# Cache copies of the first attention stage moved from SyncE's queue to ScalarE's, and the bias tables regrouped, in a hybrid attention decoder step

### What does this kernel compute?

```python
def diff_attention(q, k, v, q_pos, k_pos, lam, slopes):
    d = q.shape[-1]
    scores = jnp.einsum('bqhcd,bkhcd->bhcqk', q, k) * (d ** -0.5)
    rel = q_pos[:, None] - k_pos[None, :]
    scores = scores - slopes[:, None, None, None] * rel.astype(jnp.float32)
    p, _ = softmax_with_lse(scores, rel >= 0)
    a = p[:, :, 0] - lam * p[:, :, 1]
    return jnp.einsum('bhqk,bkhe->bqhe', a, v)
...
        # per group g of the other branch: the window buffer of the samples, moved on by the new rows
            k_ext = jnp.concatenate([buf[:, :, 0], ka[:, :, g]], axis=1)
            v_ext = jnp.concatenate([buf[:, :, 1], va[:, :, g]], axis=1)
            ...
            total = k_ext.shape[1]
            keep = min(win, total)
            new_s[g].append(jnp.stack([k_ext[:, total - keep:], v_ext[:, total - keep:]], axis=2).astype(a_caches[g].dtype))
```

### Which lines change?

The five copies of the first attention stage are issued by ScalarE instead of SyncE, at the head of ScalarE's part of that stage and behind waits for the first two tables. The loads of the first two tables are moved out of the last tile of the v block into the same function as the other two, which SyncE reaches after that block's last stores.

```diff
                     if kind == "v" and G == 0 and i == NT:
-                        sp.wait_ge(lo_done, first_chunk[4])
-                        table_b(0)
-                        table_b(1)
...
-            def table_b(h):
-                sp.dma_start(tB[:, h % 2, :], c_bias_b[h]).then_inc(btab if h % 2 == 0 else btab2, 16)
-
             def tables(G):
                 if G == 0:
-                    for j in range(len(COPY_AT)):
-                        copy_cache(sp, len(COPY_AT) + j)
-                    for h in range(2, B_HEADS):
-                        sp.wait_ge(bs, 16 + 16 * (h - 1))
-                        table_b(h)
+                    sp.wait_ge(lo_done, first_chunk[4])
+                    for h in range(B_HEADS):
+                        if h >= 2:
+                            sp.wait_ge(bs, 16 + 16 * (h - 1))
+                        sp.dma_start(tB[:, h % 2, :], c_bias_b[h])\
+                            .then_inc(btab if h % 2 == 0 else btab2, 16)
...
             def attention_b():
+                act.wait_ge(btab, 16)
+                act.wait_ge(btab2, 16)
+                for j in range(len(COPY_AT)):
+                    copy_cache(len(COPY_AT) + j)
                 act.sem_inc(be, 16)
                 act.sem_inc(bm, 12)
                 act.sem_inc(bo, 8)
```

More of the change, by code:

```diff
@@ L623, in wait_reg @@
             eng.nop(nofuse=True)
[L625 to L632, removed]
         block = ctx.enter_context(nc.Block())
@@ L695, in block_io @@
                                     .then_inc(k_out[kk % 3], 16)
-                    if kind == "v" and G == 0 and i == NT:
-                        sp.wait_ge(lo_done, first_chunk[4])
-                        table_b(0)
-                        table_b(1)
                     if kind == "v" and G and i == 5:
@@ L1110, in _, with copy_cache @@
         def _(act):
+            def copy_cache(j):
+                b, part = divmod(j, len(COPY_PARTS))
+                g, r0, rows, piece = COPY_PARTS[part]
+                dst = na_s[g][0, b, r0:r0 + rows].rearrange("s v h e -> (s v h e)")
+                src = ca[g][0, b, r0 + DEC_T:r0 + rows + DEC_T].rearrange("s v h e -> (s v h e)")
+                act.dma_start(dst.rearrange("(a m x) -> a m x", a=16, x=piece),
+                              src.rearrange("(a m x) -> a m x", a=16, x=piece)).then_inc(copies, 16)
             def input_hi(i, half):
@@ L1188, in block_ @@
                     if u and u != 2 and i in COPY_AT and len(COPY_AT) * (u - 1) + COPY_AT.index(i) < N_COPIES:
-                        copy_cache(act, len(COPY_AT) * (u - 1) + COPY_AT.index(i))
+                        copy_cache(len(COPY_AT) * (u - 1) + COPY_AT.index(i))
                     if kind in "qk":
```

### Where does the old version spend its time?

How to read it: one execution, slowest core, us unless ns; L and a number is a source line. 1 busy time by engine, 2 the same in 40 slices (tenths; PEclk the granted TensorE clock), 3 DMA queues, 4 the chain that set the end, 5 groups by cost and what they waited for, 6 DMA issues and landing times.

```text
span 1807.8 us, 38062 instructions
## 1 busy us (share of the span) xinstructions
PE 1664.3 (92%) x14552; PEld 1356.7 (75%) x14552; DVE 725.9 (40%) x1766; ACT 598.0 (33%) x1393; POOL 663.8 (37%) x956
## 2 busy tenths in 40 slices
PE   6999889999999999999999889798887988889998
PEld 5788556778899999999987567575665656668787
DVE  5521566222471214522164533424334334378611
ACT  4421456322362224522163332423224233321300
POOL 4565110467434664346662130212103120266500
PEclk9999999999999999999999889898898988989999
DMA  4174710575417565366326776968668687756422
GB/s 153 54 232 144 243 36 12 186 254 193 148 42 253 187 223 188 97 206 209 106 82 209 238 264 226 319 215 297 216 234 293 213 294 245 234 183 198 137 95 80
DMA packets 172316, 336.24 MB, mean 186 GB/s; under 512 B 29873, under 2 KB 50738, under 8 KB 166002
## 3 DMA queue, kind: packets, MB, share of 16 engines
q1 hardware_dynamic: 143586, 221.68, 37.9%
q10 hardware_dynamic: 28560, 112.22, 18.0%
HBM read 294.05 MB, written 127.07 MB: 233 GB/s over the span
## 4 chain that ended last, share of the span: by engine, by line
PE 82%; issue 8%; DMA 2%; POOL 2%; DVE 2%; SPq 2%; ACT 2%; ACTq 0%; DVEq 0%; POOLq 0%
PE ps L1926 18%; PE ps L1927 17%; PE ps L1928 17%; PE ps L2123 4%; PE ps L2067 4%; PE ps L2016 3%; PE ps L2087 3%; PE ps L2165 2%; PE ps L1925 2%; PE ps L1924 2%; PE ps L2074 2%; PE ps L1895 2%; PE ps L2037 2%; PE ps L2148 1%; DMA k_in<-in_cache_a_kv 1%
## 5 line engine op out<-in xcount | busy, mean ns | idle before, releaser
L1926 PE MATMUL ps<-w_hi,hT 128*128 128x512 f32 x1168 | 485.4, 416 | 4.7 <-DVE w_lo L1443 2.4
L1927 PE MATMUL ps<-w_lo,hT 128*128 128x512 f32 x1168 | 470.1, 403 | 0.0
L1928 PE MATMUL ps<-w_hi,hT 128*128 128x512 f32 x1168 | 469.9, 402 | 0.0
L918 POOL TENSOR_TENSOR w_lo<-raw,w_hi 128x512 fp32r<-128x512 f32 x133 | 170.0, 1287 | 384.0 <-ACT w_hi L1127 383.3
L1926 PEld LDWEIGHTS ps<-w_hi,hT 128*128 128x128 f32 x1168 | 273.9, 234 | 44.1 <-issue 4.9
L1928 PEld LDWEIGHTS ps<-w_hi,hT 128*128 128x128 f32 x1168 | 273.5, 234 | 37.2
L1927 PEld LDWEIGHTS ps<-w_lo,hT 128*128 128x128 f32 x1168 | 274.2, 235 | 32.7
L1645 DVE STREAM_TRANSPOSE k_in<-k_in 128x512 f32<-128x512 f32 x232 | 151.0, 689 | 81.8 <-DMA k_in<-in_cache_b_kv 42.4
L1127 ACT ACTIVATE w_hi<-raw 128x512 fp32r<-128x512 f32 x153 | 94.7, 628 | 224.1 <-DMA raw<-in_w_in 189.5
L971 POOL TENSOR_SCALAR qz<-qT 64x128 f32<-64x128 f32 x208 | 109.3, 526 | 59.9 <-PE ps L2067 48.6
L2123 PE MATMUL ps<-k_in,q_rep 32*16 32x256 f32 (+2 forms) x5120 | 98.3, 344 | 35.4 <-issue 29.5
(11 more groups left out here) (218 smaller groups left out, 2588.1 us busy)
## 6 DMA issues: line engine op xcount, KB each, us to landing
out<-in_cache_a_kv ACTq DMA_DIRECT2D x29, 2040.0 KB, 9.3
k_in<-in_cache_b_kv SPq DMA_DIRECT2D x128, 256.0 KB, 4.4
v_in<-in_cache_b_kv SPq DMA_DIRECT2D x128, 256.0 KB, 4.9
raw<-in_w_in SPq DMA_DIRECT2D x104, 256.0 KB, 4.1
k_in<-in_cache_a_kv SPq DMA_DIRECT2D x104, 256.0 KB, 6.3
v_in<-in_cache_a_kv SPq DMA_DIRECT2D x104, 256.0 KB, 5.0
out<-in_cache_a_kv ACTq DMA_DIRECT2D x7, 2016.0 KB, 8.6
raw<-in_w_in ACTq DMA_DIRECT2D x40, 256.0 KB, 5.8
```

What stands on the lines that cost most here:

```text
L918: pool.tensor_tensor(lo, raw[:, q % 4, :], hi.bitcast(F32), ALU.subtract).then_inc(lo_done, 1)
L1926: pe.matmul(z, hi, wh, start=first, stop=False)
L1927: pe.matmul(z, hi, wl, start=False, stop=False)
L1928: return pe.matmul(z, lo, wh, start=False, stop=last)
```

### How fast was the old version?

| | |
|---|---|
| median of 3 runs | 1809.7 us (1809.2 to 1814.89) |
| profiled execution, its time and its span | 1809.7 us, 1807.8 us |
| mean granted clock of TensorE | 0.962 |
| PE busy | 1664.3 us (92%) |
| DVE, ACT, POOL busy | 725.9 (40%), 598.0 (33%), 663.8 us (37%) |
| chain that ended last | PE 82%, issue 8%, DMA, POOL, DVE, SPq, ACT 2% each |
| DMA | 336.24 MB, mean 186 GB/s |

### What did the forecast say?

The prediction took a chain of waits through TensorE, VectorE and ScalarE to bound the attention's start, and TensorE nearly all the span behind it. 1809.7 + 5.7 (ramp) + 1 (clock) = 1816.4 us, range 1812.9 to 1819.5.

### What happened to the run time?

New time over old: 1.0080, so slower.

| | before | after |
|---|---|---|
| median | 1812.38 us (1809.2 to 1814.89, 6 runs) | 1827.76 us (1821.1 to 1833.38, 6 runs) |
| ratio after to before, 95% interval | | 1.0080 (1.0059 to 1.0099) |
| profiled execution, span | 1807.8 us | 1826.1 us |
| mean granted clock | 0.962 | 0.957 |
| packets of ScalarE's DMA queue (q10) | 28560 for 112.22 MB | 21568 for 121.04 MB |

The kernel became 0.8% slower, about 15 us, where 6.7 us were forecast.

The account below looks back on a forecast made before the run.

Parts of the forecast that it names:

- the ramp: Pipeline start from the first values' projection to the two-map attention: a chain of waits, forecast to shift by 5.5 to 6 us.
- the copies themselves ... bound nothing ... their bytes are the same: Copies freed from SyncE's queue were claimed to bound nothing, as tables two and three are asked for later; no size given.
- Late tables: At the attention's start: first two table loads stand behind the value stores, so VectorE's bias add starts about 192.8, 3.7 us later.
- ScalarE's wait and its five issues: ScalarE waits for both tables (about 193.4), issues five copies (3.49 us); first exponential near 196.7 instead of 190.46, combination near 199.5.
- The ramp's loss is not won back: Behind the attention's ramp the span is nearly all TensorE's, so the ramp's loss of 5.5 to 6 us stays.
- The clock, 0 to 2 us, taken as 1: In the ramp, more waiting may make the low-clock loss (near 2 us now) earlier or longer: 0 to 2 us, 1 taken.
- The sum: Whole kernel: 1809.7 + 5.7 for the ramp + 1 for the clock = 1816.4 us.
- the base: Time of the kernel before from which the forecast started: 1809.7 us.

### Why was the prediction wrong in size and right in direction and mechanism of the ramp?

The outcome. The kernel took 1.0080 times as long (1.0059 to 1.0099), from 1812.4 to 1827.8 us. The forecast was 1816.4 us, 6.7 above the 1809.7 that it started from, with 1819.5 as its upper end. Two causes of nearly equal size make up the loss, and the prediction had one of them: the late tables with five copy issues behind them (called the moves here) cost about 6.5 us, and a changed access pattern of all 48 copies about 6 us.

**The failed step: "the copies themselves ... bound nothing ... their bytes are the same".** The prediction took the copies as unchanged but for their queue. The change also turned their access pattern from `(m a x)` to `(a m x)`. Each of the 16 slices became one contiguous run, and the run was cut into packets of 64,512 or 65,280 bytes where there had been 6,144 or 10,880; one packet took 2.8 us instead of 0.2 to 0.4. The bytes were indeed the same, and that was no argument. With this pattern alone in the kernel before, the ratio was 1.0034 (1.0014 to 1.0054), about 6 us. The loss arose in the second projection block, where the copies share the DMA engines with the weight chunks: one chunk was usable 8.3 us after its issue instead of 5.6, GpSimd's fixed order passed that on, and TensorE stood for 3.6 us at the start of the next block. Behind that wait its granted clock was 0.57 for 4 us, mostly the lower of its two levels (1.2 GHz), where it had been 1.00, which accounts for the other 1.9 us: from the last input transpose to the first scores of the attention it took 120.9 us instead of 115.4. With the whole change it took 122.1, with a wait of 3.7 us and clocks of 0.52 and 0.62 over 8 us. The prediction had no low clock there.

**That it is the length of the packets is shown.** With packets of 65,280 bytes at the old, interleaved places the same stretch took 120.2 us and the kernel 1.0034 times as long (1.0013 to 1.0055). With the new, contiguous places in packets of 10,880 bytes it took 116.2 us, and the kernel 0.9994 times (0.9977 to 1.0011). Packets of 43,520 bytes gave 116.6 us, with a wait of TensorE of 0.9 us and no low clock.

**How the long packets make the chunk late.** The trace of the whole change shows the order of events. SyncE's issue of the chunk ran from 129.25 to 134.95 us instead of taking 0.45 us. Of SyncE's queue, only 122 data packets moved in that time, and the store issued just before the chunk has 128, so the chunk's own packets, which follow them in the queue, came only after its issue. The last packet of ScalarE's copy, begun at 131.15, ended at 134.80. In the three kernels with packets of 64,512 and 65,280 bytes all nine long issues of this block (3.6 to 5.7 us) ended 0.15 to 0.20 us after the copy's last packet did; with 43,520 bytes, issues of up to 4.5 us ended 0.1 to 0.6 us before it. So the chunk was late by its issue, and the issue ended about when the copy did; that the packet itself holds the issue is read from this order and not tested. The Trainium skill, "DMA: Bandwidth & Descriptors", section "Queues, rings and completion order", says that an engine serves its queues in turn and changes only at the end of a packet. The traces do not show such turns as the difference: the store just ahead of the chunk moved its first data 3.4 us after its issue with packets of 10,880 bytes (127.06 to 130.45), and 3.7 us after it with the long ones (128.87 to 132.53). Not every long issue costs time: eight of the 72 chunk issues in the three window groups after the change took over 2 us, and nothing was lost there.

**Late tables: right.** The first two bias tables were moved behind the last stores of the v block. The forecast had VectorE's bias add start 3.7 us later; counted from the first scores it started at 6.2 us instead of 2.3, 4.0 later. With the late tables alone, the copies left on SyncE, the step that combines the two maps came 3.7 us later, and the attention took 138.6 us from first scores to last values instead of 134.5.

**ScalarE's wait and its five issues: right, a little short.** The forecast was a first exponential 6.2 us later and a combination about 6 us later, of which 5.7 went into its sum. Its own terms add up to more: ScalarE free at 193.4, five issues of 3.5 us and 3.0 us to the combination make 199.9, which is 6.4 us later than 193.5. Counted from the first scores the two came 7.4 us and 6.8 us later (10.96 against 3.61, 13.43 against 6.65). It is the series that costs, table, then issues (3.1 us), then exponential: with the five issues left on ScalarE and the tables loaded early again, the combination came 1.4 us later than before, and the kernel took 0.9994 times that of before (0.9976 to 1.0011).

**The ramp's loss is not won back: right.** The attention took 6.5 us more (141.0 against 134.5), and the lag of 13.4 us at its end was still 13.4 us after the three window groups.

**The clock, 0 to 2 us, taken as 1: right in kind, its size not pinned down.** TensorE's granted clock fell to 0.57 and 0.58 of full speed for parts of the ramp before, which is a stay at the lower of its levels, 1.2 GHz, for most of the stretch; it came after a stretch in which TensorE had been idle in part. After the change it was 0.57, 0.88 and 0.69 over three stretches of 4 us. What this is worth can be estimated from profiles of other variants: in four that differ from the kernel before only in how the copies are cut, with its ramp and a clock of 1.00 throughout it, the attention took 132.8 to 132.9 us. So the low clock cost about 1.7 us in the kernel before (134.5). Added to 132.8, the later combination (6.8 us) gives 139.6 for the kernel after, and 1.4 us up to its 141.0 are left for the clock, no more than before. With the moves alone the clock was 0.50 over 4 us of a fully busy TensorE, the combination came 7.2 us later and the attention took 143.4 us, which leaves 3.4 us for the clock. The forecast of 1 us more lies between them: 0.3 less and 1.7 more than before. A fifth such variant, with packets of 43,520 bytes and a clock of 0.60 over 4 us of the ramp, took 136.2 us, so a single profile does not fix this term.

**The sum.** Moves alone 1.0036 (1.0018 to 1.0053), pattern alone 1.0034, together 1.0070, against the measured 1.0080: within the intervals. The forecast of 6.7 us for the moves agrees with it, 1.0036 being 6.5 us with an interval of 3.3 to 9.6. That it agrees so closely is in part luck: in the profile after, the shift was 1.1 us larger than the 5.7 of the sum, and the clock's share 1.3 us smaller than forecast. The miss of 11.4 us is the pattern, about 6 us, the base, 2.7 us (the kernel before measured 1812.4 us in the six runs, not 1809.7), and a rest of 2.7 us that the intervals cannot resolve.

**What stays open.** The profiled execution after lost another 5.6 us in the sample stage (601.2 against 595.6 us), where the instructions are the same. Over ten profiles of kernels that do not differ there this stage took 594.7 to 605.1 us, so nothing in it is put down to the change. What holds SyncE's issue while another queue's long packets are under way is open as well.

### What carries over to other kernels?

When a DMA's access pattern changes, ask what it joins: a bulk copy over contiguous shares was here cut into packets of 64,512 and 65,280 bytes, and a load that another queue issues meanwhile can be held up until the copy ends. Keep background copies in short packets (here 11 KB cost nothing and 64 KB cost about 6 us), and keep the outermost size a multiple of 16. And when work is moved to another engine's stream, look at what it is put in series with: five issues behind a late load cost 3.1 us, the same five beside an early one 1.4.

### What did the runs show of the hardware that was not expected?

- A packet of 65,280 bytes DRAM to DRAM took 2.8 us, one of 10,880 bytes 0.41 us: much the same rate, so the long packets did not make the copies faster (9.1 us to landing against 9.5), but others waited: the kernel with them took 1.0034 times as long.
- In the second projection block three issues of a 256 KB load on SyncE, normally 0.43 us, took 3.6 to 5.7 us while the copies of ScalarE's queue ran in packets of 43 KB or more, and at most 0.65 us with shorter ones. With packets of 64 KB each of them ended 0.15 to 0.20 us after the last packet of the copy.
- In the three kernels with 64 KB packets TensorE waited 3.0 to 3.7 us for a chunk, and its granted clock then was 0.57 over 4 us in two of them and 0.52 and 0.62 over 8 us in the third; with 43 KB packets it waited 0.9 us and the clock stayed at 1.00. The low clock made up 1.9 to 3.0 us of a loss of 4.8 to 6.7.
- A copy whose outermost size was 12, 21 or 5 ran on 12, 7 or 5 DMA engines; with it the kernel took 1.0052 times as long (1.0033 to 1.0072).
